# A hybrid transformer block in split fp32: small tables are moved and padding is added in SBUF, so that the operands of the matmuls start at other places in 4096 bytes

## The chip, the cores and the metric

One core of a Trainium2 chip runs the whole program in one launch. The metric is device time in microseconds (us), the median over the runs; lower is better.

## The reference

The input is one sequence of 256 tokens with 2048 features. The reference runs two blocks over it, all in float32:

- a conformer block: RMS norm, a product to 2 x 2048 features with a gate, a causal depthwise convolution of 31 taps, layer norm, SiLU and a product back; then a squared-ReLU MLP (2048 to 8192 to 2048) and a norm;
- a hybrid block: a mixer of 8 heads of gated delta rule and 8 heads of block attention, with one input product and one output product; cross-attention of 4 heads to a memory of 256 tokens; a gated feed-forward (2048 to 2 x 5632, a convolution of 3 taps, SiLU, back to 2048) and a last norm.

What matters for the change is the form of the large products:

```python
h = rmsnorm(x, g)
x = x + sq_relu_mlp(h, w1, w2)      # square(relu(h @ w1)) @ w2
x = x + (silu(conv(h @ w_gate) + b) * (h @ w_up)) @ w_down
```

All weights are streamed from HBM once, 422 MB in total.

## The kernel before

**Layout.** Features lie on the 128 partitions, tokens along the row. An activation of 2048 features is 16 k-tiles of 128 partitions x 256 tokens.

**Split operands.** Most products are not made in plain float32. Each operand is split into a high part of the short float type `float32r` and a low part, the rest. A product is then three matmuls: high weight x high activation, high weight x low activation, low weight x high activation. A split activation made by `side_by_side` holds, for each k-tile, 256 high and 256 low values beside each other, so a k-tile is 2048 bytes of a partition's row. There are three such buffers of 16 k-tiles: `h_operand` (the normed input of every product with `h`), `mlp_hidden` (the hidden activations of the MLP, two chunks of 8 k-tiles) and `mid_operand` (the mixer's output, the cross-attention's output, and the hidden activations of the feed-forward, four chunks of 4 k-tiles). The operand of the conformer's output product is held in two separate buffers, `conv_hi` and `conv_lo`, 1024 bytes a k-tile.

**Weights.** A weight slot is 512 KB, 4096 bytes a partition. SP loads it into one of four `w_raw` buffers (L490), ACT writes its high part into one of four `w_hi` (`act_hi`, L507), DVE the low part into one of four `w_lo` (`dve_lo`, L514). The programs of the engines are written out by hand; semaphores order them, and the weights run four slots ahead.

**The products.** There are four forms:

- `pe_wide_product` (L606 and L608) for the MLP, the cross-attention's queries and the feed-forward. For each k-tile, one matmul streams the high and the low half together, 512 columns, against the high weights (L606), and one streams the high half, 256 columns, against the low weights (L608). I call this a pair. A slot is 8 pairs.
- `pe_product` (L555) for the conformer's output, the mixer's input and output and the cross-attention's output. It makes the three matmuls singly, 256 columns each. With `tokens_out` the roles are swapped: the activation is the stationary operand and 512 columns of weights are streamed.
- `pe_plain_product` (L577 and L580) in the conformer's input and the memory's keys and values: plain float32, without a split, from `h_plain` (the same bytes as `h_operand`, used earlier) and `mem_scaled`.
- small products of the two mixers and the attention, on `delta_work`, `heads`, `scratch` and others.

**Stages.** In order: conformer input (L580, to about 260 us), keys and values, conformer output (L555, from 289 us), MLP (L606/L608, 379 to 1089 us; chunks of 1024 hidden features, each "up" product from `h_operand` followed by the "down" product of the chunk before from `mlp_hidden`), mixer input with the delta rule beside it (L555, 1089 to 1507 us), mixer output (L555, from 1507 us), cross-attention, and the feed-forward (L606/L608, from 1655 us; `FFN_ORDER`: gate and up products of two chunks from `h_operand`, then a down product from `mid_operand`).

**Where buffers lie.** `buffers()` allocates SBUF by a stack: a buffer starts where the last one ended, and a scope (`with ExitStack()`) that closes gives its bytes back to the next. The padding buffers (`below_conv_hi`, `below_mid`) exist only to move what follows. By the sizes of the code, in bytes of a partition's row: `x_residual` is 16384, `h_operand` 32768 (`h_plain` lies under it), `mem_k` and `mem_v` 4096 each, the twelve weight buffers 4096 each, `squares` and two `scratch` 4096 each, `rows` 2048, `double_gain` 64, `masks` 4096, `feature_columns` 3976 and `epsilons` 16. Then come the scope `first` of the conformer and the MLP (`mlp_hidden`, `conv_out`, `gate`, `glu` and the rest) and, on the same bytes later, `heads` (two of 16384), the delta rule's and the attention's buffers (`delta_work` among them), and, on bytes of those, `mid_operand`. So before the change the starts are:

| buffer | start | past a multiple of 4096 |
|---|---|---|
| `h_operand`, `h_plain` | 16384 | 0 |
| `w_raw`, `w_hi`, `w_lo` | 57344 and on | 0 |
| `mlp_hidden`, `mem_scaled` | 128984 | 2008 |
| `conv_hi` | 145368 | 2008 |
| `conv_lo` | 190128 | 1712 |
| `delta_work` | 171424 | 3488 |
| `mid_operand` | 175520 | 3488 |

A k-tile of 2048 bytes on from such a place lies at the place plus 2048, and the next one at the first place again.

## Time and profile before

| | us |
|---|---|
| median of 3 runs | 2413.55 (2413.54 to 2415.4) |
| the profiled execution's own time | 2411.59 |
| its span, first to last instruction | 2410.1 |
| TensorE busy (matmul) in the span | 2388.3 |
| DVE busy | 1660.0 |
| ACT busy | 1106.2 |
| GpSimd busy | 59.8 |

PE is TensorE's matmul, PEld its weight load, which runs beside matmuls. Busy times of matmuls are modelled and overlap; the distance between two starts is measured. "Chain" is the sequence of work that ended last, followed back from the end. The granted TensorE clock was 0.999 of full over the span.

### The profile page before, as it was taken

Reading aid. Unit: us, or ns where it says so; the run is one execution under the profiler, and the core shown is the slowest. Engines: PE = TensorE matmul, PEld = TensorE weight load, DVE = VectorE, ACT = ScalarE, POOL = GpSimd, SP = SyncE. Lnnn points to the kernel's source line nnn. Section 1 sums busy time; section 2 is a strip of 40 time slices with the busy share of each in tenths; the row PEclk is TensorE's granted clock in tenths of the full one; section 3 lists DMA queues with packets and bytes.
Section 4 is the critical chain, followed back from the end, with each engine's and each line's share of the span. In section 5 each row is a group of like instructions: output and inputs, shape, how many; then the busy total and the mean of one; then the engine's idle time right before and its main releaser. Section 6 shows DMA issues by size and latency. Waiting matters only on the chain.

```text
span 2410.1 us, 39484 instructions
## 1 busy us (share of the span) xinstructions
PE 2388.3 (99%) x16354; PEld 2126.7 (88%) x16354; DVE 1660.0 (69%) x2310; ACT 1106.2 (46%) x1496; POOL 59.8 (2%) x47
## 2 busy tenths in 40 slices
PE   9999999999999999999999999999999999999997
PEld 8888699888888888889997998998888888888886
DVE  5999757666666666678766455568776667677677
ACT  4000445544544544555636346556544434444444
POOL 0000000000000000000000000000100101000000
PEclk9999999999999999999999999999999999999999
DMA  7446456666666666655544455554666656666663
GB/s 246 155 146 213 141 184 188 194 187 193 191 187 191 191 191 189 189 184 169 150 129 134 125 160 161 176 180 157 194 189 186 189 184 190 186 192 188 188 191 124
DMA packets 379762, 427.96 MB, mean 178 GB/s; under 512 B 16537, under 2 KB 328129, under 8 KB 379585
## 3 DMA queue, kind: packets, MB, share of 16 engines
q1 hardware_dynamic: 374464, 421.58, 57.0%
q10 hardware_dynamic: 5120, 3.86, 0.5%
q8 instruction: 131, 2.15, 0.4%
q14 instruction: 47, 0.38, 0.0%
HBM read 423.27 MB, written 3.67 MB: 177 GB/s over the span
## 4 chain that ended last, share of the span: by engine, by line
PE 95%; DVE 2%; ACT 2%; DMA 1%; issue 1%; SPq 0%; ACTq 0%; DVEq 0%
PE product L606 39%; PE product L608 20%; PE product L555 20%; PE product L580 10%; PE product L577 1%; DVE w_lo L514 1%; ACT w_hi L507 0%; DVE x_residual L663 0%; DMA delta_work<-bias_rows 0%; ACT h_operand L831 0%; DVE scratch L741 0%; PE small L1753 0%; PE small L1688 0%; PE small L1728 0%; PE small L1464 0%
## 5 line engine op out<-in xcount | busy, mean ns | idle before, releaser
L514 DVE TENSOR_TENSOR w_lo<-w_raw,w_hi 128x1024 fp32r<-128x1024 f32 x708 | 869.2, 1230 | 527.6 <-ACT w_hi L507 526.5
L507 ACT ACTIVATE w_hi<-w_raw 128x1024 fp32r<-128x1024 f32 x708 | 747.3, 1058 | 817.0 <-PE product L608 580.0
L606 PE MATMUL product<-h_operand,w_hi 128*128 128x512 f32 x2496 | 869.3, 393 | 0.8 <-DVE x_residual L812 0.8
L608 PE MATMUL product<-h_operand,w_lo 128*128 128x256 f32 x2496 | 699.8, 280 | 0.0
L606 PEld LDWEIGHTS product<-h_operand,w_hi 128*128 128x128 f32 x2496 | 467.8, 187 | 105.1 <-DVE x_residual L812 1.2
L608 PEld LDWEIGHTS product<-h_operand,w_lo 128*128 128x128 f32 x2496 | 472.6, 189 | 0.1
L606 PE MATMUL product<-mlp_hidden,w_hi 128*128 128x512 f32 x1024 | 355.3, 391 | 0.0
L608 PE MATMUL product<-mlp_hidden,w_lo 128*128 128x256 f32 x1024 | 287.4, 281 | 0.0
L606 PE MATMUL product<-mid_operand,w_hi 128*128 128x512 f32 x704 | 248.9, 397 | 0.0
L555 PE MATMUL product<-h_operand,w_hi 128*128 128x256 f32 x1280 | 237.9, 288 | 0.3 <-DVE w_lo L514 0.3
L606 PEld LDWEIGHTS product<-mlp_hidden,w_hi 128*128 128x128 f32 x1024 | 191.6, 187 | 41.5
L580 PE MATMUL product<-h_plain,w_raw 128*128 128x256 f32 x1024 | 222.6, 380 | 1.4 <-DMA w_raw<-in_cc_w_in 1.4
L580 PEld LDWEIGHTS product<-h_plain,w_raw 128*128 128x128 f32 x1024 | 194.7, 190 | 29.0 <-DMA w_raw<-in_cc_w_in 1.8
L555 PEld LDWEIGHTS product<-h_operand,w_hi 128*128 128x128 f32 x1280 | 199.2, 192 | 3.9 <-issue 1.3
L608 PE MATMUL product<-mid_operand,w_lo 128*128 128x256 f32 x704 | 198.7, 282 | 0.0
L608 PEld LDWEIGHTS product<-mlp_hidden,w_lo 128*128 128x128 f32 x1024 | 194.2, 190 | 0.0
L1169 DVE SCALAR_TENSOR_TENSOR conv_out<-glu,feature_columns,conv_out 128x256 f32<-128x256 f32 x480 | 190.8, 476 | 0.0
L663 DVE TENSOR_TENSOR x_residual<-x_residual,product 128x512 f32<-128x512 f32 x224 | 153.9, 687 | 42.9 <-PE product L608 39.1
L555 PE MATMUL product<-h_operand,w_lo 128*128 128x256 f32 x640 | 181.2, 283 | 0.0
L606 PEld LDWEIGHTS product<-mid_operand,w_hi 128*128 128x128 f32 x704 | 132.2, 188 | 32.3
L608 PEld LDWEIGHTS product<-mid_operand,w_lo 128*128 128x128 f32 x704 | 133.2, 189 | 0.0
L555 PEld LDWEIGHTS product<-h_operand,w_lo 128*128 128x128 f32 x640 | 122.7, 192 | 0.0
(325 smaller groups left out, 2214.9 us busy)
## 6 DMA issues: line engine op xcount, KB each, us to landing
w_raw<-in_mlp_w SPq DMA_DIRECT2D x256, 512.0 KB, 3.9
w_raw<-in_w_in SPq DMA_DIRECT2D x112, 512.0 KB, 3.7
w_raw<-in_w_gate SPq DMA_DIRECT2D x88, 512.0 KB, 3.5
w_raw<-in_w_up SPq DMA_DIRECT2D x88, 512.0 KB, 3.7
w_raw<-in_w_down SPq DMA_DIRECT2D x88, 512.0 KB, 4.4
w_raw<-in_cc_w_in SPq DMA_DIRECT2D x128, 256.0 KB, 2.9
w_raw<-in_w_out SPq DMA_DIRECT2D x32, 512.0 KB, 3.7
w_raw<-in_cc_w_out SPq DMA_DIRECT2D x28, 512.0 KB, 4.3
```

The source lines that it names most:

```text
L507: act.activation(k.w_hi[i % SPLIT], raw_of(k, i), ACT.Copy).then_inc(*k.act_done.mark("w_hi", i))
L514: dve.tensor_tensor(k.w_lo[i % SPLIT], raw_of(k, i), k.w_hi[i % SPLIT].bitcast(F32), ALU.subtract).then_inc(*k.dve_done.mark("w_lo", i))
L555: done = pe.matmul(out, stationary, moving, start=first and opens, stop=final, skip_group_check=True)
L577: done = pe.matmul(psum[:, part * COLS:(part + 1) * COLS], x[:, kt, cut(part)], w[:, kk, :], start=first, stop=final, skip_group_check=True)
L580: done = pe.matmul(psum[:, part * T:(part + 1) * T], w[:, kk, cut(part)], x[:, kt, :], start=first and part % 2 == 0, stop=final, skip_gro ...
L606: pe.matmul(out, hi[:, kk, n], x.both[:, kt].rearrange("p a t -> p (a t)"), start=s == 0 and kk == 0, stop=False, skip_group_check=True)
L608: done = pe.matmul(out[:, 0:T], lo[:, kk, n], x.hi[:, kt, :], start=False, stop=last and kk == WIDE_K - 1, skip_group_check=True)
L663: dve.tensor_tensor(x, x, row, ALU.add).then_inc(*k.dve_done.mark("added", *key, half))
L1169: dve.scalar_tensor_tensor(out=out, in0=tap, scalar=w, in1=out, op0=ALU.mult, op1=ALU.add).then_inc(*k.dve_done.mark("tap", t, b, j))
```

## The change

Three small tables, `double_gain`, `feature_columns` and `epsilons`, move from behind the weights to between `x_residual` and `h_operand`; they are 4056 bytes together. Three paddings are added: 40 bytes behind `h_operand`, so that what follows starts on a multiple of 4096 again; 2008 bytes behind `masks`; and 568 bytes below `delta_work` and so below `mid_operand`. By the sizes, the starts become:

| buffer | start | past a multiple of 4096 |
|---|---|---|
| `h_operand`, `h_plain` | 20440 | 4056 |
| `w_raw`, `w_hi`, `w_lo` | 61440 and on | 0 |
| `mlp_hidden`, `mem_scaled` | 131032 | 4056 |
| `conv_hi` | 147416 | 4056 |
| `conv_lo` | 192176 | 3760 |
| `delta_work` | 174040 | 2008 |
| `mid_operand` | 178136 | 2008 |

No instruction is added, removed or reordered, and no wait.

```diff
 STRIP = P // CT
 EARLY = KT // SLOT_K * 2
 WARM = 5
+BELOW_WORK = 142
 WIDE_K = SLOT_K * COLS // PAIR
 
 
@@ -284,9 +285,13 @@
 
     def buffers(self):
         self.x = self.sbuf("x_residual", [P, KT, T])
+        self.double_gain = self.sbuf("double_gain", [P, KT])
+        self.cols = self.sbuf("feature_columns", [P, N_COLS])
+        self.eps = self.sbuf("epsilons", [P, 4])
         with ExitStack() as early:
             self.normed = self.sbuf("h_plain", [P, KT, T], F32, early)
         self.h = side_by_side(self.sbuf("h_operand", [P, KT, 2, T], F32R))
+        self.sbuf("below_weights", [P, 10])
         self.mem_k = self.sbuf("mem_k", [P, NX, T])
         self.mem_v = self.sbuf("mem_v", [P, TT, NX * HD])
         self.w_raw = [self.sbuf(f"w_raw{i}", [P, SLOT_K, COLS]) for i in range(RAW)]
@@ -301,10 +306,8 @@
         self.square_sum = [b.rearrange("p k t -> p (k t)") for b in self.tmp_buf]
         rows = self.sbuf("rows", [P, 2, T])
         self.row = {norm: rows[:, i % 2, :] for i, norm in enumerate(NORMS)}
-        self.double_gain = self.sbuf("double_gain", [P, KT])
         self.mask = self.sbuf("masks", [P, len(MASKS), P])
-        self.cols = self.sbuf("feature_columns", [P, N_COLS])
-        self.eps = self.sbuf("epsilons", [P, 4])
+        self.sbuf("below_stages", [P, 502])
         self.acc_buf = [self.psum(f"product{i}", [P, 2 * 512]) for i in range(2)]
         self.bank_buf = [self.psum(f"small{i}", [P, 512]) for i in range(4)]
         with ExitStack() as first:
@@ -334,6 +337,8 @@
             self.moba_small, self.moba_root = sb("moba_small", [P, NM, 3, TT]), sb("moba_root", [P, NM, TT])
             self.v_own = sb("moba_v", [P, TT, NM * HD])
             below_mid = 2 * NG + 7 * TT * NG + 3 * 2 * TT * NG + 3 * TT * NG + TT * 2 * NG + TT + NM * 3 * TT + NM * TT + TT * NM * HD
```

## Rows read from the trace of the kernel before

**Rows 1.** The page, part 1: busy us (share of the span) and instructions of each engine.

```profile
PE 2388.3 (99%) x16354; PEld 2126.7 (88%) x16354; DVE 1660.0 (69%) x2310; ACT 1106.2 (46%) x1496; POOL 59.8 (2%) x47
```

**Rows 2.** The page, part 4: shares of the chain that ended last.

```profile
PE 95%; DVE 2%; ACT 2%; DMA 1%; issue 1%; SPq 0%; ACTq 0%; DVEq 0%
PE product L606 39%; PE product L608 20%; PE product L555 20%; PE product L580 10%; PE product L577 1%; DVE w_lo L514 1%; ACT w_hi L507 0%; DVE x_residual L663 0%; DMA delta_work<-bias_rows 0%; ACT h_operand L831 0%; DVE scratch L741 0%; PE small L1753 0%; PE small L1688 0%; PE small L1728 0%; PE small L1464 0%
```

**Rows 3.** Windows, line 606 alone: us, PE busy (count), PEld, clock, DMA share, GB/s.

```profile
468.22:512.60 44.38, 44.38 (x130) 23.96 (x129) 1.00 0.62 190
956.33:1000.70 44.37, 44.37 (x129) 23.95 (x129) 1.00 0.62 189
1789.78:1834.98 45.20, 45.20 (x129) 24.03 (x129) 1.00 0.60 187
1834.98:1925.43 90.45, 90.45 (x257) 48.19 (x257) 1.00 0.61 186
...
1970.66:2059.42 88.76, 88.76 (x257) 47.93 (x257) 1.00 0.62 190
2059.42:2104.63 45.21, 45.21 (x129) 24.04 (x129) 1.00 0.61 187
```

**Rows 4.** Timeline of PE, start us and us each: pairs on mid_operand.

```profile
1791.17 0.40 PE L606 MATMUL product<-mid_operand,w_hi 128*128 128x512 f32 x1
...
1791.53 0.39 PE L606 MATMUL product<-mid_operand,w_hi 128*128 128x512 f32 x1
...
1791.88 0.40 PE L606 MATMUL product<-mid_operand,w_hi 128*128 128x512 f32 x1
...
1792.24 0.39 PE L606 MATMUL product<-mid_operand,w_hi 128*128 128x512 f32 x1
```

**Rows 5.** The chain in order of time, start us and us: conv_hi/conv_lo, h_operand, mid_operand.

```profile
289.28 89.88 PE product L555 x768
...
1397.17 11.53 PE product L555 x96
...
1513.88 85.20 PE product L555 x720
```

**Rows 6.** Groups by line and shape, xcount | busy us, mean ns: the matmuls concerned.

```profile
L606 PE MATMUL product<-h_operand,w_hi 128*128 128x512 f32 x2496 | 869.3, 393 | 0.8 <-DVE x_residual L812 0.8
L606 PE MATMUL product<-mid_operand,w_hi 128*128 128x512 f32 x704 | 248.9, 397 | 0.0
L555 PE MATMUL product<-h_operand,w_hi 128*128 128x256 f32 x1280 | 237.9, 288 | 0.3 <-DVE w_lo L514 0.3
L555 PE MATMUL product<-mid_operand,w_hi 128*128 128x256 f32 x640 | 114.4, 282 | 0.3 <-DVE mid_operand L2662 0.3
```

**Rows 7.** Timeline of PE with h_operand stationary; then groups, its loads and mem_scaled's.

```profile
1279.92 0.39 PE L555 MATMUL product<-w_lo,h_operand 128*128 128x512 f32 x1
...
1280.60 0.39 PE L555 MATMUL product<-w_lo,h_operand 128*128 128x512 f32 x1
...
L555 PEld LDWEIGHTS product<-w_hi,h_operand 128*128 128x128 f32 x256 | 46.6, 188 | 9.8 <-issue 1.0
...
L577 PEld LDWEIGHTS product<-w_raw,mem_scaled 128*128 128x128 f32 x64 | 12.1, 191 | 14.3 <-issue 13.8 <-DVE w_lo L514 0.4
```

**Rows 8.** Groups by line and shape: line 580 on two operands, and the low halves by DVE.

```profile
L580 PE MATMUL product<-h_plain,w_raw 128*128 128x256 f32 x1024 | 222.6, 380 | 1.4 <-DMA w_raw<-in_cc_w_in 1.4
L580 PE MATMUL product<-mem_scaled,w_raw 128*128 128x256 f32 x128 | 28.1, 380 | 0.0
L715 DVE TENSOR_TENSOR mlp_hidden<-scratch,mlp_hidden 128x512 fp32r<-128x512 f32 x32 | 21.9, 685 | 0.0
L715 DVE TENSOR_TENSOR mid_operand<-heads,mid_operand 128x512 fp32r<-128x512 f32 x22 | 15.0, 681 | 0.0
```

**Rows 9.** The chain's piece of the bias DMA, and PE's longest wait behind it.

```profile
1408.88 8.90 DMA delta_work<-bias_rows
...
PE small L2131 <- DVE w_lo L514: 1.3, 1, 1.3
```

More of the change, by code:

```diff
@@ L336, in buffers @@
             below_mid = 2 * NG + 7 * TT * NG + 3 * 2 * TT * NG + 3 * TT * NG + TT * 2 * NG + TT + NM * 3 * TT + NM * TT + TT * NM * HD
+            below_mid += BELOW_WORK
+            sb("below_work", [P, BELOW_WORK])
             self.work = sb("delta_work", [P, 5, TT, CT, P])
```

## The prediction

> **What bounds the kernel now.** I read the engines' busy shares and the chain that ended last first. TensorE is busy 2388.3 of 2410.1 us [rows 1], and the chain is 95% TensorE: 59% the 512-column and 256-column matmuls of lines 606 and 608, 20% line 555, 10% line 580 [rows 2]. The reader is to see that nothing else has weight: DVE, ACT and DMA hold 5% together. So this kernel gets faster or slower by the rate at which one matmul follows another, and the change, which adds and removes no instruction, can act only through that rate or through what moved data costs the other engines.
>
> A busy time is a modelled figure, so I took the rate from distances between starts. The stages of lines 606 and 608 are pairs of a 512-column and a 256-column matmul with the same w_hi and w_lo buffers; only the moving operand differs. I cut windows from the first pair of a stage to the first pair of the next [rows 3]; instructions that reach over a cut are counted too, so the count stands one or two above the pairs. 128 pairs on mlp_hidden take 44.38 us, 346.7 ns each (one of its eight stages is shown). 128 on h_operand in the MLP take 44.37, the same. 128 on mid_operand take 45.20 and 45.21, 353.2 ns, in the two stages shown. 256 on h_operand take 90.45 us (353.3 ns) in the stage at 1835 us, just after mid_operand, but 88.76 (346.7) in the one at 1970 and in the two like it later. The DMA share (0.60 to 0.62) and the clock of 1.00 don't separate these stages. Close up, mid_operand's pairs go alternately long and short: starts at 1791.17, 1791.53, 1791.88 and 1792.24 us are 0.36, 0.35 and 0.36 apart [rows 4].
>
> For line 555, pieces of the chain divided by their count [rows 5] give 117.0 ns a matmul on conv_hi and conv_lo (89.88 us for 768), 118.3 on mid_operand (85.20 for 720) and 120.1 on h_operand (11.53 for 96).
>
> **What sets the rates apart** is then, of what the code shows, where the moving operand lies. Adding up the sizes in the order of allocation (each starts where the last ends): h_operand begins at 16384, 0 past a multiple of 4096; mlp_hidden and conv_hi lie 2008 past one, conv_lo 1712, mid_operand 3488. A k-tile of a split operand is 2048 bytes, so its tiles alternate between two such places. The weight slots begin on multiples of 4096, and the edit shifts them by exactly 4096. That the place is the cause is my reading, not something that a row proves; that mlp_hidden at 2008 and 4056 never left 346.7 ns in eight stages is the strongest row for it.
>
> **The change part by part.** After the edit h_operand lies 4056 past a multiple, mid_operand 2008, and mlp_hidden moves from 2008 to 4056, which are the two places that its tiles already use. All three then have the places at which the wide pairs ran at 346.7 ns throughout. (conv_hi and conv_lo move by 2048; their tiles, 1024 bytes apart, keep the same set of places.)
> 1. *Wide pairs on mid_operand*, 704 of them [rows 6]: from 353.2 to mlp_hidden's 346.7 ns, 704 x 6.5 = 4.6 us less. Ends: nothing, and 4.6.
> 2. *Wide pairs on h_operand*, 2496: all but the 256 at 1835 us are at 346.7 or within a few us of it together. Those 256 give 256 x 6.6 = 1.7 us. The bad end is that all take 353.3: rival C.
> 3. *Line 555 on h_operand*, 1920 matmuls (1280 with high weights [rows 6] and half as many with low ones), from 120.1 ns. No row has the new layout: mid_operand has the same tiles with hi and lo side by side (118.3), conv_hi has the new place (117.0). I take their mean, 117.65: 1920 x 2.45 = 4.7 us. Ends: 120.1 (nothing) and 117.0 (6.0 us).
> 4. *Line 555 on mid_operand*, 960 of them (640 with high weights [rows 6] and half as many with low ones), from 118.3 to the same 117.65: 0.6 us; ends nothing and 1.2.
> 5. *h_operand as the stationary operand* (384 matmuls of 512 columns): 0.68 us for three, 227 ns [rows 7]. Its weight loads would start 8 bytes past a multiple of 16. The nearest row is the load from mem_scaled, which lies at 2008: 191 ns against 188 here [rows 7]. The ends are 384 x 3 = 1.2 us more if none of it is hidden, and as much less; I take nothing, since a load runs beside the matmul before it.
> 6. *Line 580, h_plain moved from 0 to 4056*: mem_scaled at 2008 has the same mean, 380 ns [rows 8]; nothing either way. The small plain matmuls on delta_work, which moves too, are costed with it at nothing.
> 7. *ACT and DVE on moved tiles*: the low half costs DVE 685 ns on mlp_hidden and 681 on mid_operand [rows 8], so the place is worth at most 4 ns to an instruction, and TensorE, busy without a gap, covers it; without that cover the 22 instructions on mid_operand would cost 22 x 4 ns, 0.1 us. Gains, epsilons and masks are read as single columns or constants; I cost them at nothing, behind the same cover.
> 8. *The bias DMA into delta_work* (3488 to 2008 past a multiple). It takes 8.90 us on the chain, and TensorE already waits 1.3 us behind the DVE work it releases [rows 9]. There is no slack, so each us more is a us of the end. No row shows an equal DMA at the other place; I take nothing, with ends of minus 1.3 (that wait gone) and plus 8.9 (twice the time). On SP and POOL nothing is moved, and weights keep their place in 4096, so those transfers stay.
>
> The sum is 4.6 + 1.7 + 4.7 + 0.6 = 11.6 us less. The profiled execution took 2411.59 us, 1.5 around a span of 2410.1; it becomes 2400.0. The median of the runs is 2413.55, 1.96 above it, so the forecast for the median is 2402.0.
>
> [...] The new places are 8 bytes past a multiple of 16, the old ones of h_operand and mid_operand on one; yet mlp_hidden, 8 past as well, runs exactly as fast as h_operand [rows 3], which is why I charge nothing for it. [...]
>
> **The rivals.** By 0.2%, 4.8 us, I mean about what a measurement of this kernel can tell from no change.
> - *A, partial.* Only the wide pairs respond (items 1 and 2: 6.3 us less, 2407.2), or only line 555 (5.3 less, 2408.3). For it: line 555 has no row at the exact layout. Against: both kinds show steady differences between operands.
> - *B, nothing.* The rhythm is a state that TensorE falls into, set by how a stage is entered, and the place has no part in it: 2413.5. For it: h_operand shows both rates at one place [rows 3], and mlp_hidden was only ever entered from a fast stage. Against: mid_operand was slow both times shown, also when entered from h_operand at 346.7 (the stage at 2059 us), and the two operands of line 555 keep rates apart. Also here belongs that the buffers don't lie where I add them up to. [...]
> - *C, slower.* h_operand at its new place takes the 353.3 ns rhythm that it shows after 1835 us. It decides in lines 606 and 608 and costs (2496 - 256) x 6.6 = 14.8 us, mid_operand then gains nothing either, and line 555 gives back 5.3: 2423.1. It turns slower than before once more than 800 of the 2240 pairs are long. For it: that rhythm held for two chunks once entered. Against: 1024 pairs on mlp_hidden.
>
> **How the numbers follow.** Forecast 0.51, A 0.13, B 0.23, C 0.13. A lies just below 2408.7, so most of it counts as faster and a little as the same: faster 0.62, same 0.25, slower 0.13. The range takes in the best ends (4.6 + 1.7 + 6.0 + 1.2 + 1.3 = 14.8 less, 2398.8) and goes up over B with some of the bias DMA's bad end, to 2416; it leaves out C. The forecast's own range is 2399 to 2408.
>
> **What would show it.** Right: 128 pairs on mid_operand in 44.4 us; the four blocks of h_operand after the first down stage in 88.8; line 555 on h_operand near 117.6 ns; the other groups unchanged. Wrong: any stage of h_operand at 90.4 us or more (C); mid_operand still at 45.2 and h_operand at 120 (B); a bias DMA well over 8.9 us with a longer wait of L2131.

## The result and the profile after

The changed kernel takes 2426.6 us (median of 4 runs, 2423.84 to 2428.32) against 2413.55 of the kernel before (4 runs, 2411.91 to 2415.4). The ratio on record is 1.0046 with a 95% interval of 1.0024 to 1.0069; the two medians by themselves give 1.0054. It is slower, by 13 us. The profiled execution took 2426.61 us, with a span of 2425.1: 15.0 us above the span of before.

Lines of the diffed file stand 5 higher now: L611 and L613 make the wide pairs, L560 the single matmuls, L585 the plain product, L512 and L519 the high and low weights. The first view is the page's parts 1 and 4, busy time and the chain that ended last; they answer to [rows 1, 2].

```profile
PE 2403.1 (99%) x16354; PEld 2123.3 (88%) x16354; DVE 1660.6 (68%) x2310; ACT 1107.5 (46%) x1496; POOL 59.7 (2%) x47
...
PE 97%; ACT 1%; DVE 1%; issue 0%; DMA 0%; ACTq 0%; DVEq 0%
```

The same matmuls as before occupy TensorE for 14.8 us longer; the other engines do what they did. The second view, windows of PE, cuts the whole run at the first matmul of each large part: conformer output, MLP, mixer input, mixer output with the cross-attention, feed-forward to the end (us, PE busy and count, clock, DMA share, GB/s).

```profile
288.23:379.09 90.86, 90.86 (x771) 1.00 0.57 181
379.09:1102.89 723.80, 723.80 (x4100) 1.00 0.60 186
1102.89:1514.84 411.95, 404.60 (x4834) 1.00 0.52 148
1514.84:1662.65 147.81, 147.30 (x1149) 1.00 0.52 168
1662.65:2425.10 762.45, 749.57 (x4238) 0.99 0.59 182
```

The kernel before, cut at the same matmuls, has 90.29, 710.45, 417.71, 147.74 and 755.20. So the MLP lost 13.35 us, the feed-forward 7.25, the conformer's output 0.57 and the mixer's output 0.07; the mixer's input gained 5.76, and the opening ahead of the first cut 0.48. The sum is 15.0, the whole difference of the spans. The third view, windows of L611 alone, answers to [rows 3]: one stage of h_operand, one of mlp_hidden and one of h_operand in the MLP, then mid_operand and h_operand in the feed-forward.

```profile
379.09:469.94 90.85, 90.65 (x257) 48.24 (x257) 1.00 0.61 184
469.94:515.15 45.21, 45.21 (x130) 24.03 (x129) 1.00 0.60 188
515.15:560.36 45.21, 45.21 (x130) 24.12 (x129) 1.00 0.61 186
1799.83:1845.04 45.21, 45.21 (x129) 24.04 (x129) 1.00 0.61 186
1845.04:1935.47 90.43, 90.43 (x257) 48.22 (x257) 1.00 0.61 187
```

Every large stage, whatever its operand, now runs at 45.21 us for 128 pairs, 353.2 ns each. The slow rhythm, which before the change mid_operand had, and h_operand in the stage at 1835 us and in 32 pairs of the cross-attention's queries, has become everyone's; the time of mid_operand's own pairs has not changed at all. DMA share and clock are as before. What else the prediction named stands in the next rows: the groups (count, busy us, mean ns), pieces of the chain (start, us; the first line is one of before, the rest are of after), and one wait (us in total, times, longest).

```profile
L560 PE MATMUL product<-h_operand,w_hi 128*128 128x256 f32 x1280 | 229.5, 283 | 0.0
...
L585 PE MATMUL product<-h_plain,w_raw 128*128 128x256 f32 x1024 | 222.7, 380 | 0.0
...
L720 DVE TENSOR_TENSOR mlp_hidden<-scratch,mlp_hidden 128x512 fp32r<-128x512 f32 x32 | 21.9, 685 | 0.0
L720 DVE TENSOR_TENSOR mid_operand<-heads,mid_operand 128x512 fp32r<-128x512 f32 x22 | 15.0, 681 | 0.0
```

```profile
1102.27 20.42 PE product L555 x168
```

```profile
1103.06 11.31 PE product L560 x96
1115.27 19.34 PE product L560 x168
...
1417.58 8.85 DMA delta_work<-bias_rows
...
1521.55 85.21 PE product L560 x720
```

```profile
PE small L2136 <- DVE w_lo L519: 1.6, 1, 1.6
```

Line 560 on h_operand takes 11.31 / 96 = 117.8 ns a matmul in one piece of the chain and 19.34 / 168 = 115.1 in the next, for which line 555 took 20.42 / 168 = 121.5 before; behind the first few matmuls of that piece the starts are 113 ns apart. So it has two rhythms after the change, and the group of its high weights is 8.4 us shorter (229.5 us, before 237.9 [rows 6]). On mid_operand it takes 85.21 us where it took 85.20. The bias DMA is where it was, and the wait behind it is 1.6 us for 1.3 [rows 5, 9].

**Where the buffers lie: an estimate.** No trace shows an address, so a place in the kernel is an estimate from the sizes in the code, and the runs can say only whether the distance to the weights that follows from it fits the rates. The plain sums do not fit. By them, the operand's start minus the start of the first high weights, modulo 256, is 216 for `mlp_hidden` in both kernels, 216 for `h_operand` and `mid_operand` after the change, and 160 for `mid_operand` before. In e5, where the code sets the starts itself, starts at 216 modulo 256 took 356.7 ns a pair and starts at 160 took 346.7; here `mlp_hidden` took 346.7 before, all three took 353.2 after, and `mid_operand` took 353.2 before.

The estimate used from here on, called the rounded sums, counts each buffer's size as rounded up to a multiple of 32 bytes. That is supposed, not shown. Then 4056 bytes of tables count 4096 (64 + 4000 + 32), the padding of 40 bytes counts 64, and the change did almost the reverse of what it says: h_operand moves by 4096, so by nothing modulo 4096, and the weights behind it by 64 more.

| buffer | plain sums, before | after | rounded sums, before | after | measured ns a pair, before | after |
|---|---|---|---|---|---|---|
| `h_operand` | 0 | 216 | 0 | 192 | 346.7; 353.3 in the stage at 1835 us | 353.2 |
| `mlp_hidden` | 216 | 216 | 0 | 224 | 346.7 | 353.2 |
| `mid_operand` | 160 | 216 | 224 | 224 | 353.2 | 353.2 |
| `conv_hi` | 216 | 216 | 0 | 224 | no pairs | no pairs |

By their sizes, all weight slots and all k-tiles lie at multiples of 256 from each other, so one number says how an operand lies against every weight that it meets. The rounded sums fit what pairs by themselves took: 346.7 or 353.3 ns at 0 (e5, e6), 353.3 at 192 and at 224 (e8). By them h_operand kept its place modulo 4096 and its pairs went from 346.7 to 353.2 ns, while mid_operand moved by 64 modulo 256 together with the weights and its pairs kept 353.2. That this number, and not the place modulo 4096, sets the period of a pair is what the experiments had to show. Distances below are always operand's start minus the start of the high weights, modulo 256: in e5, e6, e8 and e9 as their code sets them, in the kernel by the rounded sums.

### The profile page after: what moved, and what is told of

Read it like the earlier page. It is cut to its first block, busy times and chain, and to the rows that moved or that the text cites. A ratio compares the mean times of both kernels' runs of the same rounds, so it can differ in the third digit from the quotient of the medians.

```text
span 2425.1 us, 39484 instructions
## 1 busy us (share of the span) xinstructions
PE 2403.1 (99%) x16354; PEld 2123.3 (88%) x16354; DVE 1660.6 (68%) x2310; ACT 1107.5 (46%) x1496; POOL 59.7 (2%) x47
## 4 chain that ended last, share of the span: by engine, by line
PE 97%; ACT 1%; DVE 1%; issue 0%; DMA 0%; ACTq 0%; DVEq 0%
PE product L611 40%; PE product L613 21%; PE product L560 20%; PE product L585 10%; PE product L582 1%; ACT w_hi L512 0%; DMA delta_work<-bias_rows 0%; PE small L1758 0%; DVE w_lo L519 0%; PE small L1693 0%; PE small L1733 0%; PE small L1469 0%; PE small L1706 0%; PE small L2143 0%; PE small L1708 0%
## 5 line engine op out<-in xcount | busy, mean ns | idle before, releaser
L519 DVE TENSOR_TENSOR w_lo<-w_raw,w_hi 128x1024 fp32r<-128x1024 f32 x708 | 868.5, 1229 | 537.0 <-ACT w_hi L512 535.0
L512 ACT ACTIVATE w_hi<-w_raw 128x1024 fp32r<-128x1024 f32 x708 | 747.5, 1058 | 828.8 <-PE product L613 596.4
L611 PE MATMUL product<-h_operand,w_hi 128*128 128x512 f32 x2496 | 883.4, 398 | 0.8 <-DVE x_residual L817 0.8
L613 PE MATMUL product<-h_operand,w_lo 128*128 128x256 f32 x2496 | 702.5, 281 | 0.0
L611 PEld LDWEIGHTS product<-h_operand,w_hi 128*128 128x128 f32 x2496 | 470.3, 188 | 116.5 <-DVE x_residual L817 1.2
L613 PEld LDWEIGHTS product<-h_operand,w_lo 128*128 128x128 f32 x2496 | 469.0, 188 | 0.1
L611 PE MATMUL product<-mlp_hidden,w_hi 128*128 128x512 f32 x1024 | 362.0, 397 | 0.0
L613 PE MATMUL product<-mlp_hidden,w_lo 128*128 128x256 f32 x1024 | 288.7, 282 | 0.0
L611 PE MATMUL product<-mid_operand,w_hi 128*128 128x512 f32 x704 | 248.9, 397 | 0.0
L611 PEld LDWEIGHTS product<-mlp_hidden,w_hi 128*128 128x128 f32 x1024 | 192.3, 188 | 47.1
L560 PE MATMUL product<-h_operand,w_hi 128*128 128x256 f32 x1280 | 229.5, 283 | 0.0
L585 PE MATMUL product<-h_plain,w_raw 128*128 128x256 f32 x1024 | 222.7, 380 | 0.0
L585 PEld LDWEIGHTS product<-h_plain,w_raw 128*128 128x128 f32 x1024 | 194.7, 191 | 28.0 <-issue 1.1
L613 PE MATMUL product<-mid_operand,w_lo 128*128 128x256 f32 x704 | 198.5, 282 | 0.0
L560 PEld LDWEIGHTS product<-h_operand,w_hi 128*128 128x128 f32 x1280 | 194.4, 189 | 3.7 <-issue 1.3
L613 PEld LDWEIGHTS product<-mlp_hidden,w_lo 128*128 128x128 f32 x1024 | 193.6, 189 | 0.0
L560 PE MATMUL product<-h_operand,w_lo 128*128 128x256 f32 x640 | 178.3, 279 | 1.8 <-issue 1.8
L611 PEld LDWEIGHTS product<-mid_operand,w_hi 128*128 128x128 f32 x704 | 132.2, 188 | 32.4
L613 PEld LDWEIGHTS product<-mid_operand,w_lo 128*128 128x128 f32 x704 | 133.1, 189 | 0.0
L560 PEld LDWEIGHTS product<-h_operand,w_lo 128*128 128x128 f32 x640 | 120.4, 188 | 2.0 <-issue 2.0
```

Source lines behind the costliest of these rows:

```text
L512: act.activation(k.w_hi[i % SPLIT], raw_of(k, i), ACT.Copy).then_inc(*k.act_done.mark("w_hi", i))
L519: dve.tensor_tensor(k.w_lo[i % SPLIT], raw_of(k, i), k.w_hi[i % SPLIT].bitcast(F32), ALU.subtract).then_inc(*k.dve_done.mark("w_lo", i))
L560: done = pe.matmul(out, stationary, moving, start=first and opens, stop=final, skip_group_check=True)
L585: done = pe.matmul(psum[:, part * T:(part + 1) * T], w[:, kk, cut(part)], x[:, kt, :], start=first and part % 2 == 0, stop=final, skip_gro ...
L611: pe.matmul(out, hi[:, kk, n], x.both[:, kt].rearrange("p a t -> p (a t)"), start=s == 0 and kk == 0, stop=False, skip_group_check=True)
L613: done = pe.matmul(out[:, 0:T], lo[:, kk, n], x.hi[:, kt, :], start=False, stop=last and kk == WIDE_K - 1, skip_group_check=True)
```

## The experiments

Each kernel ran beside a run of the kernel before on the same chip. Four small kernels measure the pairs by themselves: all operands lie in one buffer, whose parts are addressed by bytes, and blocks of matmuls of one form follow each other. They were used to tell a place from a distance, since in the kernel one padding moves several buffers.

### e1, e2, e3: which of the moves matters

e1 only shifts everything behind h_operand by 4096:

```diff
         self.h = side_by_side(self.sbuf("h_operand", [P, KT, 2, T], F32R))
+        self.sbuf("below_weights", [P, 1024])
```

> Kernel before with 4096 bytes of padding behind h_operand: every buffer behind it lies 4096 further, all places modulo 4096 and the place of h_operand as before. Theory 'place' (the rhythm depends on where an operand lies modulo 4096): h_operand and mlp_hidden stay at 346.7 ns a pair (44.4 us for 128), mid_operand at 353.2, time as before within 4 us. Rival 'distance' (what counts is the whole address, so the weights' move by 4096 against h_operand is what changed): mlp_hidden or h_operand go to 353.2 ns, some 15 us slower. Rival 'state' (a rhythm picked at the start and kept, by chance of the run): either, with all stages alike.

2409.5 us (before beside it: 2412.76). Windows of the wide matmuls, mid_operand and the h_operand stage behind it:

```profile
1789.40:1834.61 45.21, 45.21 (x130) 24.03 (x129) 1.00 0.59 187
1834.61:1923.37 88.76, 88.76 (x257) 47.87 (x257) 1.00 0.60 190
```

All distances are as before, and so are the rates, except that the stage behind mid_operand now runs at 346.7 ns where before it had 353.3 [rows 3]. A shift alone costs nothing; at distance 0 h_operand has two rates at one place and in one position of the program.

e2 moves the tables and the padding of 10 floats as the change does, and sets the other paddings so that `mlp_hidden` and `mid_operand` keep their place by the sum of the sizes:

```diff
+        self.double_gain = self.sbuf("double_gain", [P, KT])
+        self.cols = self.sbuf("feature_columns", [P, N_COLS])
+        self.eps = self.sbuf("epsilons", [P, 4])
...
+        self.sbuf("below_weights", [P, 10])
...
+        self.sbuf("below_stages", [P, 1014])
```

> The change for h_operand alone: it starts 4056 past a multiple of 4096, mlp_hidden 2008 and mid_operand 3488 as before. Theory 'place': h_operand at 353.2 ns a pair with an even rhythm (235 and 118), 14.8 us slower there; line 555 on h_operand gains 8 us as in the changed kernel; mlp_hidden back at 346.7 (6.7 us of the 15 returned). Rival 'state': mlp_hidden takes 353.2 too although its own place is that of before, because it is entered from h_operand in the slow rhythm.

2422.89 us, 10.1 above before. Windows of L610 on mlp_hidden and h_operand in the MLP, and on mid_operand:

```profile
470.51:515.72 45.21, 45.21 (x130) 24.02 (x129) 1.00 0.58 186
515.72:560.92 45.20, 45.20 (x129) 24.06 (x129) 1.00 0.61 186
1795.95:1841.18 45.23, 45.23 (x130) 24.07 (x129) 1.00 0.59 187
```

The move of h_operand and the weights against each other is enough for most of the loss: mlp_hidden, not meant to move, is slow too, at 353.2 ns a pair. By the rounded sums the distances are 192 (h), 224 (mlp) and 192 (mid). By itself this run fits the rival 'state' as well; e10 decides between the two.

e3 moves `mlp_hidden` by 2048 bytes, which leaves its distance at 0; a second padding of 512 floats, not shown, keeps mid_operand at its place modulo 4096:

```diff
+        self.sbuf("below_stages", [P, 512])
```

> Kernel before with mlp_hidden moved from 2008 to 4056 alone; h_operand at 0, mid_operand at 3488. Theory 'place' with the order of the two places counting: mlp_hidden at 353.2 ns, 1024 x 6.5 = 6.7 us slower, h_operand at 346.7. Rival 'state': mlp_hidden stays at 346.7 since h_operand hands it the fast rhythm; time as before.

2412.72 us (before: 2412.76). Windows of L609, one stage on mlp_hidden:

```profile
468.12:512.49 44.37, 44.37 (x129) 24.00 (x128) 1.00 0.60 190
```

346.7 ns as before. The step of 2048 bytes that the change, by its own sums, gives mlp_hidden is harmless; the step that it gives by the rounded sums is 2080 (64 + 2016).

### e5 and e6: pairs by themselves

e5 runs blocks of wide pairs and of single matmuls against weights at a multiple of 4096, with the operand at 13 starts (all counted from the start of the one buffer), each block after a pause and once more without one. No other engine works. Its inner loop, cut down:

```python
for part in range(2):
    for kk in range(4):
        matmul(o, at(hi + w, 128), at(x, 512), ...)          # x = operand + k-tile * 2048
        matmul(o[:, 0:256], at(lo + w, 128), at(x, 256), ...)
```

> The matmuls by themselves, with no other engine at work: blocks of 64 pairs (512 and 256 columns) and of 192 single matmuls (256 columns, hi-hi, hi-lo, lo-hi) on an operand that starts 0, 8, 16, 32, 64, 128, 256, 512, 1024, 1440, 2008, 3488 or 4056 past a multiple of 4096, weights at 0, once each after a pause of TensorE and once in reverse order without one; a few with the weights 4096 further. It computes no part of the reference. Theory 'place': the period of a block depends on the start alone, the same after a pause and without, 346.7 at some and 353.2 at others (4056: 353.2, 0: 346.7; singles 120 at 0). Rival 'state': blocks after a pause are alike and those without one keep the period of the block ahead. Rival 'traffic' (ACT and DVE writing weights beside TensorE make the difference): all blocks at 346.7.

Windows of PE over 24 pairs each: operand at 8, 32, 256 and 4056 after a pause, and 256 without one.

```profile
70.35:78.83 8.48, 8.48 (x50) 1.00 0.00 0
116.06:124.38 8.32, 8.32 (x50) 1.00 0.00 0
184.79:193.11 8.32, 8.32 (x50) 1.00 0.00 0
...
323.29:331.85 8.56, 8.56 (x50) 1.00 0.00 0
481.24:489.72 8.48, 8.48 (x51) 1.00 0.00 0
```

8.32 us are 346.7 ns a pair, 8.48 are 353.3, 8.56 are 356.7. So with the weights held still the operand's start sets the rate, with no other engine at work. Two expected values failed: after a pause the block at 0 took 353.3 ns (expected 346.7) and the one at 4056 took 356.7 (expected 353.2). Starts of 2008 and 4056, both 8 bytes past a multiple of 16, which I had taken for mlp_hidden's fast places, are the slowest of all with 356.7; by the rounded sums no buffer of either kernel lies so. At 256 both 346.7 and 353.3 occur. Moving the weights by 4096 bytes changed no period of a pair: 353.3 ns at 0, 346.7 at 3488 and 356.7 at 2008 and 4056, each after a pause, with the move and without it.

e6 repeats blocks of e5 with a wait and a signal at each slot, and then once more with ACT and DVE making the weights as the kernel does:

```diff
+            nc.scalar.activation(hi, raw.bitcast(F32), ACT.Copy).then_inc(made_hi, 1)
+            nc.vector.wait_ge(made_hi, i + 1)
+            nc.vector.tensor_tensor(lo, raw.bitcast(F32), hi.bitcast(F32), ALU.subtract).then_inc(made_lo, 1)
...
+                    nc.tensor.wait_ge(made_lo, i + 1)
```

> The matmuls by themselves again, now in steps as in the kernel: first with a wait and a signal at each step, then also with ACT and DVE making the weights beside. Places 0, 16, 32, 256, 2008, 3488 and 4056 after a pause of TensorE, wide pairs also entered without a pause from a place in the fast or the slow rhythm. It computes no part of the reference. Theory 'handed on': with steps, a block at 2008 or 4056 entered from 32 (346.7) keeps 346.7 and entered after a pause or from a slow one takes 353 or more; 0 takes either; 3488 shows 353.2 as in the kernel. Rival 'traffic': only the part with ACT and DVE differs from the blocks without steps. Rival 'place': every place has one period in both parts however it is entered.

Windows of PE, 24 pairs each: operand at 4056, at 0 entered from 32, at 0 entered from 4056, first with the other engines idle, then the same three with ACT and DVE at work.

```profile
184.74:193.30 8.56, 8.56 (x51) 1.00 0.00 0
363.79:372.11 8.32, 8.32 (x50) 1.00 0.00 0
499.73:508.21 8.48, 8.48 (x50) 1.00 0.00 0
...
852.72:861.28 8.56, 8.56 (x51) 1.00 0.01 2
1031.77:1040.09 8.32, 8.32 (x50) 1.00 0.01 2
1167.71:1176.19 8.48, 8.48 (x50) 1.00 0.01 3
```

The two halves agree row for row, 8.56, 8.32 and 8.48 us in both: ACT and DVE at work changed none of these periods. At 0 the pair has two rhythms: entered from a block at 346.7 ns it runs at 346.7, entered from one at 356.7 at 353.3. After a pause either occurs (353.3 in e5, 346.7 here). At 32 and at 4056 only one was seen, so the theory 'handed on', by which 4056 entered from 32 would keep 346.7, failed: it took 356.7. At 3488, the place that had been added up for mid_operand, the pair took 346.7 ns and not the kernel's 353.2.

### e4 and e7: mid_operand and h_operand moved in the kernel

Both were run before the distance was thought of: e4 was meant to put mid_operand at 2008 by the sum of the sizes. By the rounded sums it pads the second scope so that mid_operand lies at distance 0 instead of 224:

```diff
+            below_mid += 654
+            sb("below_work", [P, 654])
             self.work = sb("delta_work", [P, 5, TT, CT, P])
```

> Kernel before with mid_operand (and delta_work) moved from 3488 to 2008 alone; h_operand at 0, mlp_hidden at 2008. Theory 'handed on' (an operand 8 past a multiple of 16 keeps the rhythm of the stage ahead of it): h_operand at 0 comes in at 346.7 ns, so mid_operand runs at 346.7 too: 704 x 6.5 = 4.6 us faster, and the feed-forward's h_operand stages all at 346.7. Rival 'place': mid_operand at 353.2 as in the changed kernel, time as before within 2 us.

2403.72 us (before beside it: 2407.12). Windows of L608, mid_operand and the h_operand stage behind it:

```profile
1788.23:1832.60 44.37, 44.37 (x129) 24.00 (x129) 1.00 0.59 189
1832.60:1921.35 88.75, 88.75 (x258) 48.00 (x257) 1.00 0.61 190
```

The gain that the prediction had looked for on mid_operand is there once the buffer has h_operand's distance: 353.2 to 346.7 ns. The theory 'handed on', on record for this run, forecast the same; e6 speaks against it. Line 557 on mid_operand pays for it with 86.39 us for 720 where it had 85.20 [rows 5].

e7 gives h_operand the distance 32, the rest as before:

```diff
+        self.sbuf("below_h", [P, 8])
         self.h = side_by_side(self.sbuf("h_operand", [P, KT, 2, T], F32R))
+        self.sbuf("below_weights", [P, 1016])
```

> Kernel before with h_operand 32 bytes further (place 32), every other place as before, buffers behind it 4096 further. From the matmuls by themselves (wide pairs 346.7 at 32 however entered, three singles 350 to 353 against 360 at 0): wide pairs at 346.7 in every h_operand stage, line 555 on h_operand at 117 to 118 ns in place of 120, 1920 x 2.5 = 4 to 6 us faster. Rival 'place alone modulo 4096 is not it, small shifts count for nothing': time and rhythms as before.

2406.35 us (before beside it: 2407.12): two single runs, too close to tell apart. Windows of L608: h_operand in the MLP, and behind mid_operand.

```profile
512.90:557.28 44.38, 44.38 (x130) 24.03 (x129) 1.00 0.61 190
...
1831.46:1920.21 88.75, 88.75 (x258) 48.06 (x257) 1.00 0.60 190
```

Here too 32 behaves as by itself: 346.7 ns in these stages of h_operand, the one behind mid_operand included. Line 557 on h_operand took 117 to 118 ns in most of its steady stretches (11.22 us for 96, 116.9 ns, where line 555 took 120.1 before [rows 5]), as expected, and the mixer's input 414.07 us for the 417.71 of the profiled run of before; the whole time does not show the 4 to 6 us that were forecast.

### e8 and e9: distance, and the two halves of the weights

e8 goes through distances in steps of 32, repeats them 256 higher and adds seven from 1440 to 3552 (those that its expectation calls the kernels' own come from sums of sizes; no trace shows them), for wide pairs, single matmuls and the operand as the stationary side.

> [...] New theory 'distance': the rhythm depends on the operand's start minus the weights' start, modulo 256. The matmuls by themselves, distances 0 to 480 by 32, 16 and the kernels' own 1440, 1472, 1504, 1984, 2016, 2048 and 3552, in three forms (wide pairs, three singles, operand stationary), the wide ones also in reverse order without a pause. It computes no part of the reference. Expected by it: equal periods at equal distance modulo 256 (224, 480, 1504, 2016, 3552 alike; 192, 448, 1472, 1984 alike; 0, 256, 2048 alike); wide 353.2 at 224 and 192, 346.7 at 16, 32 and 160, either of them at 0; singles 360 at 0, 347 at 192, 355 at 224, 350 at 32. Rival 'modulo 2048 or 4096': 224, 480 and 1504 differ. Rival 'place': no pattern by distance.

Windows of 24 pairs at 32, 192 and 224, then at 288 and 3552; and of 54 single matmuls at 0 and at 192 (the last two rows).

```profile
65.33:73.65 8.32, 8.32 (x50) 7.38 (x49) 0.00 (x0) 0.00 (x0) 1.00 0.00 0
151.68:160.16 8.48, 8.48 (x50) 7.37 (x49) 0.00 (x0) 0.00 (x0) 1.00 0.00 0
169.14:177.62 8.48, 8.48 (x50) 7.36 (x49) 0.00 (x0) 0.00 (x0) 1.00 0.01 2
203.93:212.25 8.32, 8.32 (x51) 7.38 (x50) 0.00 (x0) 0.00 (x0) 1.00 0.00 0
429.62:438.10 8.48, 8.48 (x50) 7.37 (x49) 0.00 (x0) 0.00 (x0) 1.00 0.00 0
443.63:450.11 6.48, 6.48 (x56) 6.48 (x55) 0.00 (x0) 0.00 (x0) 1.00 0.01 3
526.61:532.72 6.11, 6.11 (x56) 6.11 (x55) 0.00 (x0) 0.00 (x0) 1.00 0.00 0
```

288 runs as 32 does, 3552 as 224, and after a pause the other repeats of wide pairs agree to 0.5 ns as well (at 0, 256 and 2048 it is one or the other of the two rhythms): over these distances, what counts is the remainder modulo 256. Two more distances showed a second rhythm, though: entered without a pause in this run, 64 and 320 ran at 353.4 in place of 348.9, and 3552 once at 346.7 in place of 353. The rates of the changed kernel are those of its distances: 353.3 at 192 and at 224, with the alternation of long and short pairs at 224 (345 and 361 ns in turn) that mid_operand showed [rows 4]. Single matmuls take 6.48 / 54 = 120 ns at 0 and 113 at 192, so the same move that slows h_operand's pairs speeds line 560 on it. At 1472, which is 192 modulo 256, they took 117.8: these are the two values that line 560 shows in the changed kernel. With the operand as the stationary side, a matmul of 512 columns took 226.7 ns at 0, 228.9 at 192 and 233 to 234 at the others.

e9 moves the low weights against the high ones as well, 64 combinations, for wide pairs and for single matmuls.

> The matmuls by themselves with two distances: the operand 0 to 224 past the high weights by 32, and the low weights shifted 0 to 224 by 32 against the high ones; wide pairs and three singles, each after a pause. It computes no part of the reference. Theory 'distance': the periods change with both; the column without a shift repeats the first study (wide 353 or 346.7 at 0, 346.7 at 32, about 349 at 64, 351 at 128, 346.7 at 160, 353 at 192 and 224). Open: whether any pair of distances goes under 346.7 for a wide pair or under 347 for three singles.

Windows of 24 pairs, operand and low weights both 64 past the high ones, and both 192:

```profile
290.12:298.28 8.16, 8.16 (x50) 7.21 (x49) 0.00 (x0) 0.00 (x0) 1.00 0.00 0
...
811.58:819.74 8.16, 8.16 (x50) 7.23 (x49) 0.00 (x0) 0.00 (x0) 1.00 0.01 2
```

Two combinations reach 340.0 ns; all others lie between 344.5 and 353.5. Each was measured once, after a pause. The single matmuls lay between 113.3 and 124.5 ns; three at 113.3 are 340.0, under the 347 that the question names.

### e10: the changed kernel without its padding of 40 bytes

```diff
         self.h = side_by_side(self.sbuf("h_operand", [P, KT, 2, T], F32R))
-        self.sbuf("below_weights", [P, 10])
```

h_operand stays where the change puts it; by the rounded sums the weights and what follows go back by 64. Distances: h 0, mlp 224, mid 224.

> [...] Theory 'distance': h_operand's first stage at 346.7 ns a pair again, line 555 on h_operand back at 120 ns, mlp_hidden and mid_operand still at 353.2; time between 2410 and 2422 us. Rival 'tables' (their new place or the padding below is what costs): stages as in the changed kernel, 2426 us.

2418.84 us (before beside it: 2415.31). Windows of L610 on mlp_hidden and h_operand in the MLP:

```profile
469.77:515.00 45.23, 45.23 (x130) 24.04 (x129) 1.00 0.58 186
515.00:559.38 44.38, 44.38 (x129) 23.93 (x129) 1.00 0.60 188
```

h_operand is back at 346.8 ns in this stage and all but two others, without having moved, between stages of mlp_hidden at 353.2. The two are the stage behind the first on mid_operand and the first of the MLP, which the expectation had named: it starts at 347 and goes on at 354, the other rhythm of distance 0. The high-weight group of L559 on h_operand is back too, at 237.8 us, where it was 237.9 before [rows 6] and 229.5 after the change. This run separates the operand's own place from its distance to the weights, and it shows that a slow neighbour does not always hand its rhythm on. The windows and the group are those of single runs; the time lies within the range that was forecast.

### e11 and e12: the best distances in the kernel

```diff
         self.h = side_by_side(self.sbuf("h_operand", [P, KT, 2, T], F32R))
+        self.sbuf("below_weights", [P, 16])
...
+        self.sbuf("below_w_lo", [P, 48])
         with ExitStack() as early:
...
+            below_mid += 8
+            sb("below_work", [P, 8])
```

This is e11; in e12 the three paddings are 48, 16 and 8 floats.

> The kernel before with padding alone: 48 floats ahead of the early weights (light half 192 bytes further from the heavy half, modulo 256), 16 floats behind h_operand and 8 floats below delta_work, so that h_operand, mlp_hidden and mid_operand all lie 192 bytes past the heavy weights, modulo 256. Theory distance (the period of a pair is set by operand minus weights modulo 256, heavy and light half alike): every wide stage runs at the 340.0 ns that the same pair of distances gave by itself. Wide pairs on h 2496 x 6.7 = 16.7 us less and 1.7 us for the stage of h that ran at 353.3, on mlp_hidden 1024 x 6.7 = 6.8 less, on mid_operand 704 x 13.2 = 9.3 less, single matmuls on h 1920 x 2.2 = 4.3 less, on mid 0.6 less, h as the stationary side about 1 more: some 38 us less than before, span near 2372. Rival handed-on rhythm (the period of a stage is carried in from the work ahead of it, whatever the places): stages stay at 346.7 or 353.2, span 2405 to 2425. Rival next bound (the weights are not made ready faster than 346.7 a pair): pairs keep 346.7 in the mean and TensorE shows waits on VectorE or ScalarE, some 10 us less than before.

2421.06 us (median of 5 runs, 2419.81 to 2421.75) against 2412.99 of before (10 runs): a ratio of 1.0034, with an interval of 1.0020 to 1.0048. A miss. One window of L610, on mlp_hidden:

```profile
471.07:515.87 44.80, 44.80 (x129) 24.04 (x129) 1.00 0.59 187
```

Every large stage runs at 350.0 ns, none at 340.0. That is neither the value measured by itself nor one of the rivals' values: by itself this combination gave 340.0 and in the kernel 350.0, from the first pair on.

> As e11_192 with the distances 64: 16 floats ahead of the early weights, 48 floats behind h_operand, 8 floats below delta_work, so that the light weights and all three operands lie 64 bytes past the heavy weights, modulo 256. Theory distance: every wide stage at 340.0 ns a pair as with 192, single matmuls at 353.7 ns for three (as with 192, 353.3), h as the stationary side some 2.5 us more than before: some 36 us less than before, span near 2374. Rival (192 alone is a good distance in the kernel, as the pairs of one stage differ from the blocks that were measured by themselves): 348.9 ns a pair, the value of distance 64 with both halves alike, span near 2415. Rival handed-on rhythm: 346.7 or 353.2, span 2405 to 2425.

2378.37 us (median of 6 runs) against 2412.99. The ratio on record, over all six, is 0.9882, with an interval of 0.9845 to 0.9920. Four runs took 2377.06 to 2378.4, two 2398.87 and 2399.84, and the profiled one is of those two. Its windows of L610: mlp_hidden in the MLP, and mid_operand.

```profile
467.80:511.32 43.52, 43.52 (x129) 24.03 (x129) 1.00 0.62 193
...
1777.63:1822.43 44.80, 44.80 (x129) 24.06 (x129) 1.00 0.59 188
```

The MLP runs at 340.0 ns, and from 1641.62 us, where the wide pairs start again after single matmuls on mid_operand, at 350.0: one combination, two rhythms in one run. 2112 of the 4224 pairs lie behind that point; at 340.0 they would take 2112 x 10.0 = 21.1 us less, and the four shorter runs are 20.5 us shorter (2398.87 - 2378.37). That they kept 340.0 throughout is worked out from this, since none of them was profiled. e12 is the best version here: 35 us below the kernel before, and in its two longer runs still 13 to 14 below.

## Why the prediction was wrong

**The step that failed** is the one under "What sets the rates apart": *Adding up the sizes in the order of allocation (each starts where the last ends)*. The distances that follow from it do not fit the rates: at 216 modulo 256 e5 measured 356.7 ns a pair, and no large stage of either kernel ran so. By the rounded sums, the estimate that does fit, h_operand is not 4056 past a multiple of 4096 afterwards, the weights do not "keep their place in 4096", and mlp_hidden never lay at 2008. With it fell the rule drawn from those places: mlp_hidden ran at h_operand's rate in eight stages not because two different places are both good, but because both had, by that estimate, the distance 0 to the weights. The tables of starts ahead of the prediction fail in the same way. That the operand's start matters was right; that its place modulo 4096 decides was not. The variable is the distance to the weights modulo 256 (e8: 346.7 ns at 32 and at 288, 353 at 224 and at 3552, after a pause; e10: h_operand back at 346.8 in its own place), and by the rounded sums the change moved h_operand and mlp_hidden off 0, which cost 13.35 us in the MLP alone, and left mid_operand at 224.

Step by step:

1. *Wide pairs on mid_operand* (4.6 us less): nothing. 45.21 us for 128 pairs as before, at the same distance. e4 gives the gain at distance 0.
2. *Wide pairs on h_operand* (1.7 less): the 256 pairs stayed at 353.3, and the others joined them. Of these 2240, 32 pairs of the cross-attention's queries were at 353 already. The stages of h_operand in the MLP and the feed-forward took 14.0 us more. This is rival C's loss, near its price of 14.8.
3. *Line 555 on h_operand* (4.7 less): right in direction, but too small: some stretches run at 117.8 ns, close to the 117.65 that was forecast, others at 113. Added up over all its stretches, the distances between starts are 8.4 us shorter (220.4 us for 228.9). The part became 5.8 us shorter, since TensorE waited 1.6 us more in it (7.35 for 5.73, span less busy); the rest of the difference is not accounted for. The reason for the gain is the distance 192 and not conv_hi's place: at 0 again, in e10, it is gone (237.8 us for the high-weight group, where it was 237.9 before).
4. *Line 555 on mid_operand* (0.6 less): nothing, 85.21 for 85.20 us.
5. to 8. *Stationary h_operand, line 580, DVE on moved tiles, bias DMA* (nothing): right or nearly so. The stationary form went from 234.1 to 234.9 ns between starts, 0.3 us in all; 380 ns, 685 and 681 ns, and 8.85 us for 8.90 are as before [rows 8, 9]. The rows of mem_scaled, though, which stood for a start at 2008, were by the rounded sums rows of distance 0, and could not show what a move costs.

**What had no step** is mlp_hidden. Its 1024 pairs went from 346.7 to 353.2 ns, 1024 x 6.5 = 6.7 us. The prediction had it at two places which "its tiles already use", and so nothing could happen to it; a distance to the weights that changes was not thought of.

**The rivals.** C came nearest, at 2423.1 us with a chance of 0.13: it has h_operand's loss, mid_operand's missing gain and a gain on line 555, and lacks mlp_hidden. But it took that loss for a rhythm that belongs to a place, so its number is nearer than its reason. B held the clue: "that the buffers don't lie where I add them up to" was named there with a time of no change, as if a wrong place could only be harmless. By the rounded sums the change indeed did not do what it says, and it was that which cost time. Of B's other half a part is true: at distance 0 a pair has two rhythms (e1, e6), which is why h_operand showed two rates at one place.

**The 8 bytes, and the other engines.** The prediction charged nothing for places 8 bytes past a multiple of 16, because mlp_hidden ran as fast as h_operand. The rhythm at a true 8 bytes past a multiple of 16 was measured in e5: 353.3 ns against 346.7 at 16 and 32, so 6.6 ns a pair. Distances of 192 and 224, multiples of 16, cost the same 6.6 ns (353.3 in e8); a start off a multiple of 16 is not needed for it. In the kernel the question did not arise by the rounded sums: mlp_hidden was never 8 past one. The other engines are not needed for it either: ACT and DVE changed no period in e6 (8.56, 8.32 and 8.48 us in both halves), and with TensorE alone at work the period ran from 340.0 ns (e9) to 356.7 (e5) in blocks of the same pair that differ in how the moving operand and the two weights lie against each other.

What stays open is why the distance matters: no row shows it. Nor is it settled what chooses between two rhythms at one distance (346.7 and 353.3 at 0, 340.0 and 350.0 at the combinations of e11 and e12).

## What to carry to other kernels

Hold added-up places against measured rates before arguing from them: with a padding of 40 bytes, meant to hold still what follows it, h_operand's pairs in the MLP ran at 353.2 ns, and without it they ran at 346.8 again in all its stages there but the first (e10). In a kernel bound by matmuls with weights that change at each one, read the distance between the starts of moving operand and weights modulo 256, and measure a pair by itself at a few distances; here the changed kernel and e12 lie 48 us apart, 2% of the whole. A pair measured by itself is no promise for the kernel: e11 missed its 340.0 ns. Where a distance has two rhythms, time several runs, since one run may show only one of them.

## What the runs showed of the hardware that was not expected

- The period of a pair (512 and 256 columns of `float32r`, two weight loads) depends on operand minus weights modulo 256: after a pause 346.7 ns at 16, 32 and 160, 348.9 at 64, 350.0 at 96, about 351 at 128, 353.3 at 192 and 224, and 356.7 at 2008 and 4056 (both 216 modulo 256), in e5 and e8. The granted clock was 1.00 in the windows of these pairs.
- Some distances have two stable rhythms: 346.7 or 353.3 at 0, and 340.0 or 350.0 with operand and low weights both 64 past the high weights, all four kept over whole stages of the kernel (before, e12). With both 192 past them 340.0 was seen in a short block and 350.0 in the kernel (e9, e11); short blocks also gave 348.9 or 353.4 at 64, and once 346.7 for 353 at 224 (e8).
- Single matmuls of 256 columns prefer another distance than pairs: 120 ns at 0, 113 (or 117.8, a second rhythm) at 192 (e8). What is best for one product is not for another that reads the same buffer.
